# Expert gate and up weights with eight consecutive features in each partition

### What does this kernel compute?

```python
def grouped_moe(x, router_w, router_bias, w_gate, w_up, w_down):
    ...                       # gates: tokens x 16, two nonzero in each row
    def step(acc, ew):
        g_e, wg_e, wu_e, wd_e = ew          # (1024,512), (1024,512), (512,1024)
        h = jax.nn.silu(x2 @ wg_e) * (x2 @ wu_e)
        return acc + (h @ wd_e) * g_e[:, None].astype(x2.dtype), None
    out, _ = lax.scan(step, jnp.zeros_like(x2), (gates.T, w_gate, w_up, w_down))
```

### What does the change do?

The row index of a gate or up matrix, 1,024 long, was split as (k p): partition p held rows p, 128 + p, and so on, eight pieces of 2 KB. It is now split as (p k): partition p holds rows 8p to 8p + 7, one piece of 16 KB. To match, the gather of block k takes the features 8f + k, so that its weights are read from `x_nat` with a step of eight elements of 4 bytes. The down matrix keeps its order, in pieces of 4 KB. The branch for overfull experts is changed in the same way.

```diff
@@ load_expert (gate and up)
-                src = src.rearrange("(k p) n -> p k n" if isinstance(e, int) else "a (k p) n -> p (a k) n", p=P)
+                src = src.rearrange("(p k) n -> p k n" if isinstance(e, int) else "a (p k) n -> p (a k) n", p=P)
                 load(u, src)
@@ gather
             k = dst_at * 4 + c
             last = products(tokens_dst[:, c * P:c * P + P],
-                            [(x_nat[:, t + 1, k * P:k * P + P], sources[:, t, :]) for t in range(2)])
+                            [(x_nat[:, t + 1, :].rearrange("p (f k) -> p k f", k=KC)[:, k, :], sources[:, t, :])
+                             for t in range(2)])
@@ overflow, load
-                            src = a[name][layer, bass.ds(e, 1)].rearrange("a (k p) n -> p (a k) n", p=P)
+                            order = "a (k p) n -> p (a k) n" if name == "moe_w_down" else "a (p k) n -> p (a k) n"
+                            src = a[name][layer, bass.ds(e, 1)].rearrange(order, p=P)
```

### What did one profiled run look like?

One profiled execution on the slowest core, in us unless ns is written; L12 is line 12 of the kernel. 1 busy time (PEld: TensorE's weight loads), 2 busy tenths in 40 slices (PEclk: granted clock), 3 DMA queues, 4 the chain that ended last, 5 costly groups with the idle time before them and its releaser, 6 DMA issues.

```text
span 1605.4 us, 16220 instructions
## 1 busy us (share of the span) xinstructions
PE 1442.7 (90%) x6390; PEld 924.3 (58%) x6390; DVE 447.8 (28%) x1005; ACT 278.1 (17%) x622; POOL 109.1 (7%) x212
## 2 busy tenths in 40 slices
PE   7878599999979987599999979988889997999997
PEld 6664354544436764444544448866655585888843
DVE  0992311111131332311111131355223313222201
ACT  3022110100011322110100121221224402100000
POOL 4900000000000000000000000000015500000000
PEclk9989699999989987699999989989988998999999
DMA  9611269999993061279999981311220015344420
GB/s 361 220 41 52 80 227 397 393 393 394 397 336 105 1 210 65 94 269 395 393 393 396 395 296 40 119 53 53 105 105 1 0 45 166 105 157 154 143 97 27
DMA packets 146509, 307.78 MB, mean 192 GB/s; under 512 B 5634, under 2 KB 29950, under 8 KB 146447
## 3 DMA queue, kind: packets, MB, share of 16 engines
q1 hardware_dynamic: 139968, 298.85, 50.9%
q10 hardware_dynamic: 6479, 8.07, 1.6%
HBM read 305.86 MB, written 1.06 MB: 191 GB/s over the span
## 4 chain that ended last, share of the span: by engine, by line
PE 82%; DVE 10%; DMA 3%; issue 2%; ACT 1%; POOL 0%; ACTq 0%; DVEq 0%; POOLq 0%
PE psum L231 32%; PE psum L1271 13%; PE psum L542 7%; PE psum L1307 6%; PE psum L2347 5%; DVE arena L860 3%; DMA ring<-in_moe_w_up 3%; PE psum L1318 3%; PE psum L2132 2%; PE psum L741 2%; PE psum L715 2%; PE psum L1292 2%; PE psum L423 1%; PE psum L1456 1%; PE psum L1454 1%
## 5 line engine op out<-in xcount | busy, mean ns | idle before, releaser
L231 PE MATMUL psum<-xT,ring 128*128 128x256 f32 (+2 forms) x1664 | 381.8, 392 | 6.3 <-POOLq L403 5.2
L231 PEld LDWEIGHTS psum<-xT,ring 128*128 128x128 f32 x1664 | 322.0, 195 | 63.3 <-issue 11.4
L1271 PE MATMUL psum<-ring,arena 128*64 128x512 f32 x1024 | 226.2, 594 | 2.8 <-issue 1.7
L1271 PEld LDWEIGHTS psum<-ring,arena 128*64 128x64 f32 x1024 | 73.5, 137 | 138.2 <-issue 137.8
L1307 PE MATMUL psum<-ring,arena 128*64 128x512 f32 x512 | 118.0, 615 | 1.8 <-ACT arena L1232 1.8
L231 PE MATMUL psum<-arena,x_nat 128*128 128x128 f32 x512 | 68.9, 292 | 17.2 <-issue 17.2
L231 PEld LDWEIGHTS psum<-arena,x_nat 128*128 128x128 f32 x512 | 63.3, 202 | 29.7 <-issue 28.7
L1162 DVE TENSOR_TENSOR arena<-psum,arena 64x512 f32<-64x512 f32 x32 | 22.2, 695 | 199.4 <-ACT arena L1218 199.4
L1307 PEld LDWEIGHTS psum<-ring,arena 128*64 128x64 f32 x512 | 37.0, 141 | 70.6 <-issue 68.9
L2347 PE MATMUL psum<-ring,arena 128*128 128x512 f32 x176 | 75.7, 592 | 0.0
L860 DVE SCALAR_TENSOR_TENSOR arena<-arena,vec 128x256 f32<-128x256 f32 x150 | 74.5, 571 | 0.7
(11 more groups left out here) (275 smaller groups left out, 1420.0 us busy)
## 6 DMA issues: line engine op xcount, KB each, us to landing
ring<-in_moe_w_gate SPq DMA_DIRECT2D x32, 2048.0 KB, 15.4
ring<-in_moe_w_up SPq DMA_DIRECT2D x32, 2048.0 KB, 19.7
ring<-in_moe_w_down SPq DMA_DIRECT2D x32, 2048.0 KB, 15.4
ring<-in_w_in SPq DMA_DIRECT2D x11, 2048.0 KB, 16.6
ring<-in_w_up SPq DMA_DIRECT2D x22, 1024.0 KB, 7.8
ring<-in_a_w_pw SPq DMA_DIRECT2D x6, 2048.0 KB, 19.5
ring<-in_w_down SPq DMA_DIRECT2D x5, 2048.0 KB, 7.8
ring<-in_w_kv SPq DMA_DIRECT2D x4, 2048.0 KB, 19.5
```

What stands on the lines that cost most here:

```text
L231: last = nc.tensor.matmul(dst, lhsT, rhs, start=(n == 0), stop=(n == len(pairs) - 1))
L1271: last = pe.matmul(bank(j)[part, :], tokens[:, k, side * SEATS:side * SEATS + SEATS], slot_k(u + n)[:, k, :], start=(k == 0), stop=(k == K ...
```

### What were the times without the change?

| what | value |
|---|---|
| time, median of 3 runs (lowest to highest) | 1611.61 us (1610.92 to 1615.48) |
| profiled execution's span | 1605.4 us |
| TensorE products busy | 1442.7 us, 90% of the span |
| TensorE weight loads busy (they overlap the products) | 924.3 us, 58% |
| VectorE, ScalarE, GpSimd busy | 28%, 17%, 7% |
| chain that ended last: TensorE, VectorE, DMA | 82%, 10%, 3% |
| HBM read | 305.86 MB, 191 GB/s over the span |
| from 265 to 297 us, in the first expert stage | TensorE busy 32.00 of 32.00 us at a granted clock of 1.00, DMA 394 GB/s |
| from 752 to 784 us, in the second | the same |

### What was predicted before the run?

TensorE was taken to bound the two expert stages; 1611.6 us less some 1.2 us of waits for weights, with the stepped read free, was given as 1611 us, 8 times in 10 between 1607 and 1672.

### Faster or slower?

New time over old: 1.0441, so slower.

The changed kernel takes 1684.59 us (median of four runs, 1676.80 to 1687.03) against 1611.26 us before; the ratio is 1.0441, 95% interval 1.0414 to 1.0468. By the ratio it is slower by about 71 us (the two medians lie 73 us apart).

What follows compares the result with a forecast made beforehand.

Steps and rivals of the forecast that it cites:

- TensorE bounds the expert stages and the loads run just beside it: Expert stages: one pair is 30.98 us of products without a gap; its 12.58 MB of weights take 31.9 us at 394 GB/s.
- The forecast for this part: Weight loads of both expert stages: no wait for weights left, about 0.6 us in each, some 1.2 us of 1611.6.
- TensorE takes the step at its old pace: Gather's 512 weight loads: reading x_nat with a step of 32 bytes costs nothing, the likeliest case.
- The rival named: Gather: the stepped read takes twice as long, 512 times 0.124 us, 63 us more, 1675 us; slower at all had 0.42.
- a loss of bandwidth might come from long pieces: Gate and up loads: long pieces could lose weight bandwidth, which would cost since loads have about no slack; no size given.

### Why was the prediction wrong?

The forecast was 1611 us, practically no change, with a range from 1607 to 1672; the kernel went from 1611.26 to 1684.59 us, by the ratio about 71 us. The main cause, with 62.4 of them, is that TensorE loads the gather's weights at half the pace when each element lies 32 bytes from the last. A gather half (16 products, half of the eight feature blocks) went from 1.98 to 4.00 us, 0.25 us for each load of 128 columns in place of 0.124, and the 512 products of the two stages from 68.9 to 131.3 us. With the step in the gather alone, and the loads in small pieces as before, the kernel took 1680.29 us, ratio 1.0449 to before; with the long pieces alone it took 1607.44, ratio 0.998.

- That TensorE bounds the expert stages and the loads run just beside it was right. With the long pieces alone the rate rose from 394 to 409 GB/s, the waits of 1.1 us went, and the time fell by about 3 us, 0.2% (interval 0.5 to 5.8 us). The forecast for this part was 1.2 us, which the interval holds; the 4% of bandwidth could not be collected, because TensorE frees the slots at 406 GB/s. (The forecast's own sum, 1611.6 - 1.2, is 1610.4 and not 1611; nothing hangs on it.)
- The step that failed is "TensorE takes the step at its old pace": the cost of the stepped read was put at nothing, as the likeliest case, though the profile of before had no row for it. It came to 62.4 us. What that profile did have was that the gather's loads of 128 columns already filled their 0.124 us, so any slower read would show in full, and that the pair had nothing to hide it under.
- The rival named, a read of twice the time, came true nearly to the number: 63 us were worked out for it, and 62.4 were measured. The factor of two was a round figure without a row behind it, so the closeness is in part luck. The range ended at 1672 us, under the rival's own 1675, though being slower had a chance of 0.42.
- The rival's 1675 us left out a second effect. TensorE's granted clock, 1.00 in the kernel before in all four stretches of 32 us from 265 to 393 us, had means of 0.95, 0.95, 0.95 and 0.89 there after the change. It fell from 2.4 to 1.2 GHz during the turns or the second of a pair's two gather halves, and where the fall reached the turns and the down products these ran partly at the low clock: 7.2 us more for the down products and 1.9 for the turns. With the gather's step alone, the down products lost nearly the same (125.0 us against 118.0), and with a step of two they took 118.6 us at a clock of 1.00 in those stretches, so this follows from the slow gather and not from the loads. Why a slow gather lowers the clock is not shown.
- That a loss of bandwidth might come from long pieces was wrong in its sign: the rate rose.

What makes the read slow is narrowed by two more kernels. At a step of two elements (8 bytes) a half took 2.08 us and the kernel 1607.30; at four (16 bytes) 3.93 us and 1674.82; at eight 4.00. And at half the clock a stepped half took 4.14 us, while loads without a step went from 0.11 to 0.21 us each, so TensorE's own clock doesn't set the stepped pace. The Trainium skill's page "Advanced Engine Details and Errata", section "SBUF Cachelines", says that SBUF is read in lines of 16 bytes, that at least two hits on a line are needed to absorb the latency, and that a new line on every access is penalised. The runs agree with that: two elements to a line cost 2.08 us, one to a line 3.93. The Trainium skill's page "SBUF — State Buffer", section "Door 1: The DMA port swizzle (why `[64,N]` ≈ `[32,N]`)", puts how far one can stride for free at 4 elements in float32; taken as a step of four, the measured 3.93 us is against it. That lines are the mechanism inside is the Trainium skill's account. The runs show only that the loss sets in between a step of 8 and one of 16 bytes for float32 weights; whether it goes by bytes or by elements they don't tell apart, since no other type was run.

### What carries over to other kernels?

When a layout change makes pieces of a transfer longer, look at who reads the other operand: a permutation that is free for the transfer has to be undone somewhere, and here it was undone in 512 weight loads on the critical path. Where a weight load already fills its share of the product's time, a read with one float32 element in each 16 bytes doubled it here, at the full clock; with two such elements in 16 bytes it cost 5%. And before bandwidth is bought, read from the waits how much of it the kernel can use: here 1.1 us in two stages.

### What did the runs show of the hardware that was not expected?

- The stepped weight load is nearly independent of TensorE's clock: 4.00 us for 16 at a granted clock of 1.00, 4.14 us in a stretch at 0.50. Without a step one load of 128 columns follows another after 0.11 us at 1.00 and after 0.21 us at 0.50, so at the low clock the step costs little.
- TensorE counted as busy all through, and yet its granted clock fell during the slow gather: in the stretch from 375 to 379 us products were busy 4.00 of 4.00 us, weight loads 3.77, and the clock was 0.50.
- Longer pieces lifted the weight stream above 394 GB/s, though the DMA engines had shown a full busy share at that rate, with gate and up in pieces of 2 KB and down in pieces of 4 KB. With gate and up in pieces of 4 KB or of 16 KB, and TensorE taking 406 GB/s, the stretch from 265 to 297 us shows 409 in both. In short stretches of the changed kernel, with pieces of 16 KB, it shows up to 441.
